# GLA heads: half the depth of the V and R blocks together as seven block products, the other half as four plain tiles

### What does this kernel compute?

```python
proj = x @ w_in                                   # (256, 2048) @ (2048, 6160)
q, k, v, r, z = jnp.split(proj, ...)              # v and r: 2048 columns each, 512 a head
log_a = log_sigmoid(z @ w_gk2 + b_gk) / 16.0      # decays
...                                               # chunked attention of a head: scores of q and k, times v
o = rms_norm(o, g_norm).reshape(B, S, 2048) * silu(r)
return o @ w_o
```

### What was edited?

For each head, the first half of the depth of V and R together (two depth tiles by two frame halves by two column blocks) becomes seven block products, `p0` to `p6`, of 12 matmuls each. The other half becomes four plain tiles, `v2`, `v3`, `r2`, `r3`, of 24 matmuls each, added into the same banks. Four sums of X blocks (`gla_form`) are built once ahead of head 0. Of each head's sums of weight tiles, VectorE makes two (`head_sum`) and two adding DMAs make the others. ScalarE keeps three partial products, and V and R are put together from them. Eleven tiles a head are split instead of eight; `lo` has three slots instead of four in this stage. The heads are written out instead of looped, the scores read G directly instead of a staged copy, and the second key step stands between tiles of head 0.

```diff
 ADDED = ({0: 1, 1: 2, 2: 3, 3: 4, 4: 5, 6: 6, 5: 7}, {0: 1, 1: 2, 3: 3, 2: 4, 4: 5, 5: 6, 6: 7})
+
+HEAD_AT = {name: at for at, name in enumerate(("p0", "p1", "p3", "p2", "p5", "p4", "v2", "p6", "v3", "r2", "r3"))}
...
+            def head_sums(h, n):
+
+                a = HEAD_TILES * h + 4 * G_VR
+                if n == 3:
+                    pool.wait_ge(gla_summed, 2 * h + 1)
+                    c = 2 * KEY + D + COLS * h
+                    pool.dma_start(raw[:, head_slot(h, 1)], w_in[:, KPT:2 * KPT, c:c + COLS], accum_op=ALU.add
+                                   ).then_inc(gla3_added, 16)
+                else:
+                    pool.wait_ge(lo_ready, a + HEAD_AT["p2"] + 1)
+                    c = 2 * KEY + COLS * h
+                    pool.dma_start(raw[:, head_slot(h, 0)], w_in[:, KPT:2 * KPT, c:c + COLS], accum_op=ALU.add
+                                   ).then_inc(gla4_added, 16)
...
-            def r_group(h):
-                pe.wait_ge(gla_v_split, 2 * h + 1)
-                rows_pass(2 * h + (G_VR + 1), 0, X, {(0, 0): lambda: key_pairs(h), (0, 3): lambda: weigh_gla(h)})
-                pe.wait_ge(gla_v_split, 2 * h + 2)
-                rows_pass(2 * h + (G_VR + 1), 1, X)
-
-            pe.wait_ge(halves_added, 2 * COLS_GLA + 6)
-            rows_pass(G_VR, 0, X)
-            pe.wait_ge(halves_added, 2 * COLS_GLA + 8)
-            rows_pass(G_VR, 1, X)
-            with pe.Fori(0, GLA_HEADS - 1) as h:
-                r_group(h)
-                pe.wait_ge(r_gated, 2 * h + 1)
-                rows_pass(2 * h + (G_VR + 2), 0, X, {(0, 3): lambda: turn_gla(h, 0)})
-                pe.wait_ge(r_gated, 2 * h + 2)
-                rows_pass(2 * h + (G_VR + 2), 1, X, {(1, 0): lambda: turn_gla(h, 1)})
+            def head_product(h, name, bank, stationary, start):
+
+                n = HEAD_TILES * h + HEAD_AT[name]
+                acc = ps[:, bank, :]
+                pe.wait_ge(hi_ready, 4 * G_VR + n + 1)
+                for k in range(KPT):
+                    a_hi, a_lo = stationary(k)
+                    pe.matmul(acc, a_hi, hi[:, n % 4, k, :], start=start and k == 0, stop=not start,
+                              skip_group_check=not start)
+                    pe.matmul(acc, a_lo, hi[:, n % 4, k, :], start=False, stop=not start, skip_group_check=not start)
+                pe.wait_ge(lo_ready, 4 * G_VR + n + 1)
...
+                    m = pe.matmul(acc, a_hi, lo[:, n % 3, k, :], start=False, stop=k == KPT - 1 or not start,
+                                  skip_group_check=not start)
+                m.then_inc(w_used, 1)
+
+            def head_tile(h, name, banks, second_new=False, second_free=None):
...
+                n = HEAD_TILES * h + HEAD_AT[name]
+                a = KPT * int(name[1])
+                pe.wait_ge(hi_ready, 4 * G_VR + n + 1)
+                for t in range(TB):
+                    if t and second_free is not None:
+                        pe.wait_ge(*second_free)
+                    for k in range(KPT):
+                        first = t == 1 and second_new and k == 0
+                        pe.matmul(ps[:, banks[t], :], X[:, a + k, 0, blk(t)], hi[:, n % 4, k, :], start=first, stop=True,
+                                  skip_group_check=not first)
+                        pe.matmul(ps[:, banks[t], :], X[:, a + k, 1, blk(t)], hi[:, n % 4, k, :], start=False, stop=True,
+                                  skip_group_check=True)
+                pe.wait_ge(lo_ready, 4 * G_VR + n + 1)
+                for t in range(TB):
+                    for k in range(KPT):
+                        m = pe.matmul(ps[:, banks[t], :], X[:, a + k, 0, blk(t)], lo[:, n % 3, k, :], start=False,
+                                      stop=True, skip_group_check=True)
+                m.then_inc(w_used, 1)
...
+                else:
+                    pe.wait_ge(halves_added, 2 * COLS_GLA + 6)
+                head_product(h, "p0", 0, x_block(0, 0), True)
+                if h:
+                    pe.wait_ge(r_summed, 2 * h - 1)
+                pe.wait_ge(form_lo, FORMED_GLA + FORM_LO[S1])
+                head_product(h, "p1", 1, form(S1), True)
+                head_product(h, "p3", 3, x_block(KPT, 0), True)
+                pe.wait_ge(product_kept, 3 * h + 1)
+                pe.wait_ge(form_lo, FORMED_GLA + FORM_LO[S2])
+                head_product(h, "p2", 0, form(S2), False)
+                if h:
+                    turn_gla(h - 1, 0)
+                pe.wait_ge(product_kept, 3 * h + 2)
+                pe.wait_ge(form_lo, FORMED_GLA + FORM_LO[S4])
+                head_product(h, "p5", 1, form(S4), False)
+                if h:
+                    turn_gla(h - 1, 1)
+                key_pairs(h)
+                pe.wait_ge(product_kept, 3 * h + 3)
+                head_product(h, "p4", 0, form(S3), False)
+                head_tile(h, "v2", (3, 0), False, (r_differed, h + 1))
+                head_product(h, "p6", 0, x_block(KPT, 1), False)
+                head_tile(h, "v3", (3, 0))
+                head_tile(h, "r2", (1, 2), True, (r_summed, 2 * h) if h else None)
+                weigh_gla(h)
+                head_tile(h, "r3", (1, 2))
+
+            for h in range(GLA_HEADS):
+                head(h)
             h = GLA_HEADS - 1
-            r_group(h)
-            rows_late(G_GWO, F, lambda j: (go_lo, 2 * j + 2), ((r_gated, 2 * h + 1), (r_gated, 2 * h + 2)), {
+            rows_late(G_GWO, F, lambda j: (go_lo, 2 * j + 2), ((gla_v_split, 2 * GLA_HEADS), (pairs_copied, GLA_HEADS)), {
                 (0, 2): lambda: turn_gla(h, 0), (1, 0): lambda: turn_gla(h, 1)})
             out_pair(G_GWO, RES_GWO, lambda j: (go_lo, 2 * j + 2), FORMED_GWO + 4)
...
+            def head_hi(h, name):
+
+                n, f = HEAD_TILES * h + HEAD_AT[name], G_VR - AHEAD_GLA + 2 * h
+                slot = head_slot(h, HEAD_RAW[name])
+                if name in ("p1", "p2"):
...
+                    act.wait_ge(gla4_added, 16 * h + 16)
+                else:
+                    act.wait_ge(raw_full[slot], 16 * f + (16 if name[0] == "p" else 32))
+                act.wait_ge(w_used, 4 * G_VR + n - 3)
+                act.activation(hi[:, n % 4], raw[:, slot], ACT.Copy).then_inc(hi_ready, 1)
+
+            gla_a0, gla_a1 = (gla_whole[:, 0, :, blk(t)] for t in range(TB))
+            gla_b0, gla_b1 = (gla_whole[:, 1, :, blk(t)] for t in range(TB))
...
+            def sigmoid_block(h, t):
+
+                act.wait_ge(r_summed, 2 * h + t + 1)
+                if h or t:
+                    act.wait_ge(r_gated, 2 * h + t)
+                act.activation(sig, silu_r[:, t, :], ACT.Sigmoid).then_inc(sig_ready, 1)
...
-            split_all(G_VR + 1, G_VR + 1 - AHEAD_GLA)
-            copy_v(1, (w_used, 4 * G_VR + 4), gla_v_hi[:, 1, :])
-            with act.Fori(0, GLA_HEADS - 1) as h:
-                r_window(h)
-                o_hi_gla(h, 0)
-                o_hi_gla(h, 1)
-                copy_v(0, (first_block_done, 2 * h + (ROWS_VR + 3)), gla_v_hi[:, 0, :])
...
+            act.wait_ge(decays_ready, 5)
+            head_form_high(S1)
+            head_hi(0, "p1")
+            for h in range(GLA_HEADS):
+                if h == 0:
+                    act.wait_ge(w_used, 4 * G_VR)
+                    head_form_high(S3)
+                    head_form_high(S2)
+                    head_form_high(S4)
+                    copy_halves(G_GLA + 3, COLS_GLA + 3, 1, gla_half)
+                    head_hi(0, "p3")
+                else:
+                    sigmoid_block(h - 1, 0)
+                    sigmoid_block(h - 1, 1)
+                keep(h, "p0", 0, first_kept[:, :], (go_done, h) if h else None)
+                head_hi(h, "p2")
+                keep(h, "p1", 1, second_kept, (go_done, h) if h else None)
+                head_hi(h, "p5")
+                head_hi(h, "p4")
+                keep(h, "p2", 0, silu_r[:, 0, :], (go_normed, 2 * h - 1) if h else (key_step, 8 * GLA_HEADS))
...
+            def head_lo(h, name):
+
+                n = HEAD_TILES * h + HEAD_AT[name]
+                dve.wait_ge(hi_ready, 4 * G_VR + n + 1)
+                dve.wait_ge(w_used, 4 * G_VR + n - (2 if n > 2 else 3))
+                dve.tensor_tensor(lo[:, n % 3], raw[:, head_slot(h, HEAD_RAW[name])], hi[:, n % 4].bitcast(F32), ALU.subtract
+                                  ).then_inc(lo_ready, 1)
+
+            def head_sum(h, j):
+
+                a, b = head_slot(h, 0), head_slot(h, j)
+                dve.wait_ge(raw_full[b], 16 * (G_VR - AHEAD_GLA + 2 * h) + 16)
+                dve.wait_ge(lo_ready, 4 * G_VR + HEAD_TILES * h + HEAD_AT[f"p{j - 1}"] + 1)
+                dve.tensor_tensor(raw[:, a], raw[:, a], raw[:, b], ALU.add).then_inc(gla_summed, 1)
...
+            def gla_forms():
+
+                dve.wait_ge(decays_ready, 5)
+                for i in range(2):
+                    k = slice(KPT * i, KPT * (i + 1))
...
+                dve.wait_ge(gla_added, 2)
```

(231 more changed lines are left out.)

173 lines of the change are left out of this document (83 added, 90 removed).

### What did one profiled run look like?

The page is one execution under the profiler, slowest core; times in us unless marked ns, Lnnn a source line. Parts: engine busy times, 40 slices in busy tenths (PEclk is TensorE's granted clock), DMA queues, the critical chain, the costliest instruction groups (busy, mean ns, idle before and its releaser), DMA issues.

```text
span 2126.6 us, 27191 instructions
## 1 busy us (share of the span) xinstructions
PE 2114.9 (99%) x10970; PEld 1815.3 (85%) x10970; DVE 1693.5 (80%) x1443; ACT 1172.9 (55%) x1043; POOL 183.9 (9%) x151
## 2 busy tenths in 40 slices
PE   9999999999999999999999999999999999999998
PEld 8888888988888888888898888889888888888886
DVE  5555549978988988989777445598888989989887
ACT  5443445556656656655564444445656666666562
POOL 3000000300000000000030111102000000000000
PEclk9999999999999999999999999999999999999999
DMA  9545546578989879887746544665789889888884
GB/s 308 177 139 199 174 159 227 195 230 259 259 233 291 241 230 290 243 252 221 265 152 229 179 158 158 233 221 205 213 251 262 254 237 261 251 262 256 228 254 153
DMA packets 237532, 478.91 MB, mean 225 GB/s; under 512 B 7728, under 2 KB 7728, under 8 KB 236400
## 3 DMA queue, kind: packets, MB, share of 16 engines
q1 hardware_dynamic: 204928, 406.61, 54.1%
q0 software_dynamic: 32064, 70.00, 17.9%
q10 hardware_dynamic: 432, 0.79, 0.1%
HBM read 475.27 MB, written 2.10 MB: 224 GB/s over the span
## 4 chain that ended last, share of the span: by engine, by line
PE 98%; DVE 1%; ACT 0%; DMA 0%; issue 0%; POOL 0%; ACTq 0%
PE ps L614 66%; PE ps L940 8%; PE ps L938 8%; PE ps L944 8%; PE ps L818 2%; PE ps L880 1%; PE ps L875 1%; PE ps L873 1%; PE ps L685 1%; DMA res<-in_x_dram 0%; DVE res L1736 0%; ACT hi L1155 0%; DVE ln_stats L1710 0%; PE ps L1119 0%; PE ps L783 0%; DVE res L1585 0%
## 5 line engine op out<-in xcount | busy, mean ns | idle before, releaser
L614 PE MATMUL ps<-X,hi 128*128 128x512 f32 (+1 forms) x3008 | 697.5, 377 | 1.9 <-ACT work L1474 1.2
L614 PEld LDWEIGHTS ps<-X,hi 128*128 128x128 f32 x3008 | 549.3, 188 | 102.1 <-ACT work L1474 1.4
L1357 ACT ACTIVATE hi<-raw 128x2048 fp32r<-128x2048 f32 x196 | 372.6, 1915 | 232.5 <-DVE raw L1960 150.7
L1946 DVE TENSOR_TENSOR lo<-raw,hi 128x2048 fp32r<-128x2048 f32 x196 | 444.5, 2285 | 20.4 <-PE ps L944 11.2
L1565 DVE TENSOR_TENSOR lo<-raw,hi 128x2048 fp32r<-128x2048 f32 x136 | 314.1, 2323 | 143.8 <-ACT hi L1155 142.2
L1155 ACT ACTIVATE hi<-raw 128x2048 fp32r<-128x2048 f32 x151 | 287.4, 1915 | 198.3 <-PE ps L614 158.9
L614 PE MATMUL ps<-X,lo 128*128 128x256 f32 x2816 | 387.0, 283 | 0.0
L614 PEld LDWEIGHTS ps<-X,lo 128*128 128x128 f32 x2816 | 373.2, 191 | 12.8
L1946 DVE TENSOR_TENSOR lo<-up_raw,hi 128x2048 fp32r<-128x2048 f32 x112 | 255.8, 2284 | 32.3 <-PE ps L614 32.3
L614 PE MATMUL ps<-hi,X 128*128 128x512 f32 x768 | 245.0, 394 | 0.0
L1341 ACT ACTIVATE hi<-up_raw 128x2048 fp32r<-128x2048 f32 x112 | 214.3, 1913 | 25.4 <-PE ps L944 11.2
(11 more groups left out here) (240 smaller groups left out, 2364.6 us busy)
## 6 DMA issues: line engine op xcount, KB each, us to landing
raw<-in_mlp_w_dram SPq DMA_DIRECT2D x144, 1024.0 KB, 8.2
up_raw<-in_mlp_w_dram SPq DMA_DIRECT2D x112, 1024.0 KB, 7.8
raw<-in_mlp_w_dram POOLq DMA_DIRECT2D x56, 1024.0 KB, 9.6
raw<-in_gla_w_in_dram SPq DMA_DIRECT2D x48, 1024.0 KB, 5.2
raw<-in_attn_w_qkv_dram SPq DMA_DIRECT2D x47, 1024.0 KB, 5.2
raw<-in_attn_w_o_dram SPq DMA_DIRECT2D x16, 1024.0 KB, 6.3
raw<-in_gla_w_o_dram SPq DMA_DIRECT2D x16, 1024.0 KB, 5.3
work<-in_ln_g_dram POOLq DMA_DIRECT2D x4, 1024.0 KB, 6.6
```

What stands on the lines that cost most here:

```text
L614: return pe.matmul(o, w, m, start=start, stop=stop)
L1357: act.activation(hi[:, P_AT[p] % 4], raw[:, slot], ACT.Copy).then_inc(hi_ready, 2 if p == PRODUCTS - 1 else 1)
L1946: dve.tensor_tensor(lo[:, at % 3], src, hi[:, at % 4].bitcast(F32), ALU.subtract).then_inc(lo_ready, n)
```

### How long did it take before?

| what | value |
| --- | --- |
| time, median of 3 runs | 2128.31 us (2127.29 to 2128.35) |
| the profiled execution | 2128.34 us, span 2126.6 us |
| TensorE busy | 2114.9 us (99%), 10970 matmuls |
| VectorE busy | 1693.5 us (80%) |
| ScalarE busy | 1172.9 us (55%) |
| GpSimd busy | 183.9 us (9%) |
| the chain that ended last | TensorE 98%, VectorE 1% |
| mean granted TensorE clock | 0.999 |

### What happened to the run time?

Run time went up by 0.81%.

The changed kernel takes 2145.11 us (median of four runs, 2142.99 to 2148.21), against 2128.33 us before: a ratio of 1.0081, 95% interval 1.0064 to 1.0099, or 16.8 us more. The profiled execution took 2147.14 us. It has the 48 matmuls less, and VectorE is busy 58 us longer.

What follows compares the result with a forecast made beforehand. The prediction took TensorE to bound the kernel where the change acts. It summed 2128.3 - 10.9 saved + 16 of waits in three heads + 8 in head 0 = 2141 us, range 2129 to 2147.

Steps and rivals of the forecast that it cites:

- the side and the size: Whole kernel: slower, at 2141 us against 2128.3 before; chances 0.74 slower by over 0.2%, 0.12 within, 0.14 faster.
- Saving 10.9 us on TensorE: TensorE, all heads: 12 of 192 matmuls a head go, 48 in all at 0.227 us, saving 10.9 us.
- Waits of 5.3 us in each of three heads: From head 1, TensorE's turn awaits the former head's norm: 16.2 against 10.9 us, 5.3 a head, 16 us in all.
- the prediction's list of VectorE's work: After the former R: three splits, a sum, five small operations, 12.7 us, plus some 3.5 us waiting for p2's high part.
- Waits of 8 us in head 0: Head 0: forms and second key step, 4.6 us, stand between VectorE's splits; TensorE waits 8 us for p5's low part.
- The other side: If VectorE runs far enough ahead that turns find norms done, only head 0's wait is left: 2126 us.

### Why was the prediction right on the side and the size, and where its reason was off?

**The main cause.** The change slowed the kernel by 16.8 us because of the order in which VectorE, ScalarE and GpSimd do the preparation that it adds: TensorE waits for it, 17.1 us in all, and its granted clock falls behind many of the waits. With four moves and no work left out (TensorE's turns behind p4, the second key step behind the split of p5, the second sigmoid behind the rounding of p2, p6's adding DMA ahead of the second gain), the kernel took 2129.7 us, so order alone was 15.4 of the 16.8 us. Some 5.7 us of the loss against that kernel lie between p2 of head 0 and p2 of head 1, 5.6 and 5.2 us in the two rounds behind it.

What sets the pace from head 1 on is a loop over GpSimd, DMA, ScalarE and VectorE. It takes about 53.5 us a head, where a head took 49.3 before and TensorE needs 46.5 for the new one. Its longest pieces are an adding DMA of 12.2 us, a load of 5.1 us and, on GpSimd, a multiplication by the gain of 3.2 us that stands ahead of that DMA in the program. With the DMA issued ahead of that multiplication, and nothing else changed, heads came every 51.0 us in the profiled execution: the loop no longer came last there, and TensorE's waits for rounded weights and for the norm were left. The kernel then took 2142.2 us (2139.8 to 2146.0), which overlaps the changed kernel's 2143.0 to 2148.2, so what this loop alone costs in time stays open. With the three further moves heads came every 48.2 us.

Two other parts of the change are not the cause. `lo` kept its three slots in every variant of the changed kernel, also in the one whose heads came every 47.1 us. The 8.4 MB more that are streamed left the plain loads of these weights at a median of 5.5 us, against 5.2 before.

**Saving 10.9 us on TensorE: right.** 48 matmuls less at 0.227 us: in head 1 the 12 matmuls of p1 took 2.72 us. It shows in the time only as the waits go: with the four moves made and most of VectorE's weight sums left out as well, heads came every 47.1 us against 49.3, and the kernel took 2123.6 us, 3.8 us less than before, with 3.7 us of waits still listed.

**Waits of 5.3 us in each of three heads because TensorE turns the former head's output before its norm is there: the right mechanism in head 1, put too long, and overtaken by the loop behind it.** The waits were 3.3 to 3.7 us a head, 10.6 us in all instead of 16. In head 1 the turn came 15.4 us after the start of p0 (1217.22 to 1232.58 us), where the prediction's list of VectorE's work gave 16.2; it waited 2.3 us, and p2 had waited 1.3 us for its rounded weights. From there on the wait at p2 grew (2.4, then 3.1) and the one at the turn shrank (1.3, then 0.2). With the turns moved behind p4 the time did not fall (2146.3 us), because p2 and p6 then waited for the same loop, up to 3.1 us. The prediction followed VectorE's list from the end of R. It did not follow the list of GpSimd, where p6's DMA stands behind the gains, nor on from p6 to the load of r3 and round to the next head. With the loop cut at that DMA, head 1's waits stood in every head: 1.3 us at p2 and 2.3 us at the turn, the predicted picture at 3.6 us instead of 5.3.

**Waits of 8 us in head 0 from the forms and the second key step: too large.** They were 2.9 us for p2 and 2.7 for p5, 5.6 in all. The prediction had p5's low part ready at 1182.8 us (38 us from 1144.8); it was ready at 1181.0. With the key step moved behind the split of p5, the wait of p5 went and the kernel took 2142.6 us.

**What the sum left out: the granted clock.** The predicted waits of 24 us were 17.1, and yet 2145.1 us lies above the 2141 predicted. Behind many of the waits the clock went to its lower level, and the shortfall in the profiled execution sums to 11.9 us; the sum had no term for it. With it, 2128.3 - 10.9 + 17.1 + 1.8 (an estimate of the hidden parts of 11 waits) + 11.9 = 2148.2 us, and the profiled execution took 2147.1. Had the clock stayed up inside the heads of the loop, TensorE would have waited longer there instead; that is argued and not shown. Waits that were put too long and a clock term that was put at nothing nearly offset each other: that the number came within 4 us is in good part luck.

**The other side, 2126 us if the turns found their norms done:** it needed more than that. With the turns moved behind p4 and the three other moves the time was 2129.7 us, since the weight sums still held up p2, by 2.9 us in head 0; with most of those sums left out too, that wait was 0.9 us.

What each move is worth stays open. The turns, the key step and the DMA, moved one at a time, changed the time by +1.1, -2.5 and -2.9 us, none well clear of the spread of the runs; the second sigmoid was not moved alone; all four together gave -15.4. With the DMA moved the heads came 2.5 us closer and then met the next limit, TensorE's own waits.

### What carries over to other kernels?

When a change trades matmuls for preparation on other engines, draw the loop from one round to the next over all queues, DMA issues and slot reuse included, and compare its length with TensorE's round; walking down one engine's list from a known point finds a wait but not the pace. A DMA that starts a long chain should not stand behind elementwise work in the same program. And count a TensorE wait of two or three microseconds as more than its length, because the clock may fall behind it, as it did here behind waits of 2.4 to 3.2 us.

### What did the runs show of the hardware?

- **A pause can cost nearly half as much again.** Three equal pauses of 3.2 us, put into the kernel before with all its work unchanged, cost 15.3 us instead of 10 by the medians. In the profiled execution the granted clock was below full behind two of the three (0.89 and 0.95 over 15 us), with matmuls of 512 columns 0.427 us apart instead of 0.227, which is the 1.2 GHz level against the 2.4 GHz one; behind the first pause it stayed at 1.00. By the Trainium skill, "TensorE: Matmul & The Clock Gate", section "What's actually happening", the lower rate is the default and activity lifts it; the two levels agree with the traces.
- **Equal waits did not always cost the clock.** In head 0 of the changed kernel and of the one with the DMA issued first, where both run the same program, waits of 2.9 and 2.7 us cost 5.1 us of shortfall in one profiled execution and 1.7 us in the other. In the changed kernel waits of 1.3 and 2.3 us in head 1 were followed by 0.75 over 4 us; with the DMA issued first the same two waits left the clock at 1.00 in all three heads. The times spread more as well: 2143.0 to 2148.2 us for the changed kernel, 2127.3 to 2128.5 before.
- **The same GpSimd multiplication took 1.30 us or 3.25 us.** From the timelines of GpSimd and VectorE in the changed kernel:

```profile
1223.87 1.30 POOL L646 TENSOR_TENSOR work<-work 128x512 f32<-128x512 f32 x1 [5.72 <-DVE work L2469]
1229.73 3.25 POOL L646 TENSOR_TENSOR work<-work 128x512 f32<-128x512 f32 x1 [4.57 <-DVE work L2469]
```

```profile
1229.57 2.29 DVE L2413 TENSOR_TENSOR lo<-raw,hi 128x2048 fp32r<-128x2048 f32 x1
```

The slow one started while VectorE split a tile, and ended 1.1 us after that split. The Trainium skill, "SBUF — State Buffer", section "SBUF: two separate sides", says that a VectorE operation with two SBUF inputs and a GpSimd operation that reads SBUF lock each other out for a whole instruction; these two rows agree. The difference, 1.95 us, stood in the loop.
- **The adding DMAs landed later than the plain ones.** For 1 MB of these weights the median from issue to landing was 9.0 us for the eight adding DMAs, which GpSimd issues, and 5.5 us for the plain loads, which SyncE issues; the one in the loop took 12.2 us. Whether the adding or the queue makes the difference was not tried.
